# Identity products on TensorE while it waits in norms, router, attention head and behind the GLA heads

**Profiler page.** The page is one execution under the profiler, slowest core; times in us unless marked ns, Lnnn a source line. Parts: engine busy times, 40 slices in busy tenths (PEclk is TensorE's granted clock), DMA queues, the critical chain, the costliest instruction groups (busy, mean ns, idle before and its releaser), DMA issues. The chain is left out here.

```text
span 2726.6 us, 30795 instructions
## 1 busy us (share of the span) xinstructions
PE 2409.9 (88%) x12941; PEld 1647.3 (60%) x12941; DVE 1071.3 (39%) x2322; ACT 612.3 (22%) x1035; POOL 2.2 (0%) x8
## 2 busy tenths in 40 slices
PE   7899999799788899798688998889797879989996
PEld 3488888589666799677654433333486744333432
DVE  3433245466764356527634121111158542111112
ACT  2232244445320345312101100101112111101100
POOL 0000000000000000000000000000000000000000
PEclk9899999899899999899797999999798979999998
DMA  7722133135431445240018999999520068999995
GB/s 280 263 93 93 62 122 110 62 127 183 154 130 56 155 170 186 99 160 32 16 72 362 428 426 429 426 428 387 177 94 14 3 263 354 427 427 427 429 427 237
DMA packets 131558, 599.26 MB, mean 220 GB/s; under 512 B 11724, under 2 KB 24854, under 8 KB 106006
## 3 DMA queue, kind: packets, MB, share of 16 engines
q1 hardware_dynamic: 130000, 591.87, 54.8%
q10 hardware_dynamic: 1414, 5.33, 0.6%
HBM read 594.03 MB, written 3.15 MB: 219 GB/s over the span
## 5 line engine op out<-in xcount | busy, mean ns | idle before, releaser
L138 DVE TENSOR_TENSOR n_w_low<-weights,n_w_high 128x512 fp32r<-128x512 f32 (+1 forms) x376 | 249.9, 667 | 284.7 <-ACT n_w_high L132 284.7
L151 PE MATMUL ps<-n_NH,n_w_high 128*128 128x256 f32 (+1 forms) x1056 | 345.9, 328 | 13.5 <-DVE n_w_low L138 13.4
L151 PE MATMUL ps<-n_NL,n_w_high 128*128 128x256 f32 (+1 forms) x1056 | 344.8, 327 | 0.0
L151 PE MATMUL ps<-n_NH,n_w_low 128*128 128x256 f32 (+1 forms) x1056 | 344.7, 326 | 0.0
L132 ACT ACTIVATE n_w_high<-weights 128x512 fp32r<-128x512 f32 (+1 forms) x376 | 229.5, 614 | 432.1 <-PE ps L151 386.0
L2766 PE MATMUL ps<-more,XT 128*64 128x512 f32 x1120 | 299.3, 599 | 12.9 <-DMA weights<-in_moe_w_up 7.6
L2766 PE MATMUL ps<-weights,XT 128*64 128x512 f32 x928 | 257.3, 600 | 8.5 <-DMA weights<-in_moe_w_up 7.8
L151 PEld LDWEIGHTS ps<-n_NH,n_w_high 128*128 128x128 f32 x1056 | 202.7, 192 | 31.2 <-DVE n_NL L488 13.1
L151 PEld LDWEIGHTS ps<-n_NL,n_w_high 128*128 128x128 f32 x1056 | 202.7, 192 | 16.5
L151 PEld LDWEIGHTS ps<-n_NH,n_w_low 128*128 128x128 f32 x1056 | 202.6, 192 | 16.4
L2766 PEld LDWEIGHTS ps<-more,XT 128*64 128x64 f32 x1120 | 93.7, 138 | 175.4 <-issue 174.7
(11 more groups left out here) (558 smaller groups left out, 3346.4 us busy)
## 6 DMA issues: line engine op xcount, KB each, us to landing
more<-in_moe_w_up SPq DMA_DIRECT2D x38, 2048.0 KB, 32.0
more<-in_moe_w_down SPq DMA_DIRECT2D x38, 2048.0 KB, 28.8
weights<-in_moe_w_gate SPq DMA_DIRECT2D x32, 2048.0 KB, 29.5
more<-in_moe_w_gate SPq DMA_DIRECT2D x32, 2048.0 KB, 31.2
weights<-in_moe_w_up SPq DMA_DIRECT2D x26, 2048.0 KB, 29.8
weights<-in_moe_w_down SPq DMA_DIRECT2D x26, 2048.0 KB, 29.7
weights<-in_w_in SPq DMA_DIRECT2D x20, 2048.0 KB, 8.3
weights<-in_mod_w SPq DMA_DIRECT2D x18, 2048.0 KB, 9.1
```

What stands on the lines that cost most here:

```text
L138: dve.tensor_tensor(low, self.source(q), high.bitcast(F32), ALU.subtract).then_inc(self.low_ready, 1)
L151: ins = pe.matmul(out, a, b, start=(first and i == 0), stop=(last and i == 2))
```

**Starting point.**

| what | value |
|---|---|
| time, median of 3 runs | 2724.44 us (2719.18 to 2730.72) |
| profiled execution, its own time | 2728.47 us |
| its span | 2726.6 us |
| mean granted TensorE clock | 0.944 |
| PE busy | 2409.9 us (88%) |
| DVE busy | 1071.3 us (39%) |
| ACT busy | 612.3 us (22%) |
| HBM read | 594.03 MB, 219 GB/s over the span |

**Task.**

```python
def rms_norm(x):
    xf = x.astype(jnp.float32)
    return (xf * lax.rsqrt(jnp.mean(xf * xf, axis=-1, keepdims=True) + RMS_EPS)).astype(x.dtype)
...
    h = layer_norm(x, ln_in_g, ln_in_b)
    for i in range(DEPTH_2):
        mix = hybrid_mixer(h, w_in[i], ...)
        h = layer_norm(DEEPNORM_ALPHA * h + mix, ln1_g[i], ln1_b[i])
        ffn = hierarchical_moe(h, moe_w_rg[i], moe_b_rg[i], moe_w_re[i], moe_b_re[i],
                               moe_w_gate[i], moe_w_up[i], moe_w_down[i])
        h = layer_norm(DEEPNORM_ALPHA * h + ffn, ln2_g[i], ln2_b[i])
    return h
```

**Change tried.** A helper multiplies the 128x128 identity by itself in fp32, `count` times, into a bank of PSUM that is not read before it is written again. It is called in eight places on TensorE's queue, with counts of 8, 20, 32 or 52.

```diff
--- before.py
+++ after.py
@@ -35,6 +35,7 @@
 EXTRA_SLOTS = 5
 EXPERT_LANDED = STAGE_SEMAPHORES - SLOTS - EXTRA_SLOTS
 LOOP_SLOTS = 6
+AWAKE_SHORT, AWAKE_MIDDLE, AWAKE_LONG = 8, 20, 32
 LOG_FLOOR = 2.0 ** -63
 
 
@@ -68,6 +69,12 @@
         self.n += 1
         ins.then_inc(self.sem, 1)
         self.eng.wait_ge(self.sem, self.n)
+
+
+def keep_awake(pe, S, bank, count):
+
+    for _ in range(count):
+        pe.matmul(S["ps"][:, bank, 0:P], S["ident"][:], S["ident"][:], start=True, stop=True)
 
 
 class Ring:
@@ -464,12 +471,15 @@
 
     def sum(self, pe):
         if self.prepared:
+            keep_awake(pe, self.S, 7, AWAKE_SHORT)
             return
+        keep_awake(pe, self.S, 7, AWAKE_SHORT)
         for d in range(DT):
             pe.wait_ge(self.squares, d + 1)
             ins = pe.matmul(self.S["ps"][:, 0, 0:self.W], self.S["ones"][:], self.N[:, d, :], start=(d == 0),
                             stop=(d == DT - 1))
         ins.then_inc(self.summed, 1)
+        keep_awake(pe, self.S, 7, AWAKE_MIDDLE)
 
     def statistics(self, dve):
         rstd = self.rstd
@@ -1084,6 +1094,7 @@
                                     start=True, stop=True)
                 ins.then_inc(folded, 1)
 
+            keep_awake(pe, S, 0, AWAKE_LONG)
             pe.wait_ge(masks_in, 16)
             for x in range(8):
                 if x:
@@ -1420,6 +1431,7 @@
                 pe.wait_ge(squares, d + 1)
                 ins = pe.matmul(ps[:, 7, 0:T], ones[:], N[:, d, 0:T], start=(d == 0), stop=(d == DT - 1))
             ins.then_inc(summed, 1)
+            keep_awake(pe, S, 6, AWAKE_SHORT)
             for d in range(DT):
                 pe.wait_ge(scaled, d + 1)
                 for a in range(TT):
@@ -1497,6 +1509,8 @@
 
             @block.tensor
             def _(pe):
+                if out is None:
+                    keep_awake(pe, S, 7, AWAKE_LONG)
                 for a in range(TT) if out is None else ():
                     pe.wait_ge(x_ready, a + 1)
                     for d in range(DT):
@@ -2103,6 +2117,7 @@
                         prep.low_products(pe)
                     elif h == 2:
                         prep.gate_products(pe)
+                keep_awake(pe, S, 0, AWAKE_LONG + AWAKE_MIDDLE)
 
             @block.scalar
             def _(act):
```

**After the run.** About level: a run takes 0.32% less time than it did.

| what | before | with the change |
|---|---|---|
| median of 10 runs each | 2727.12 us (2719.18 to 2735.76) | 2715.82 us (2711.49 to 2721.97) |
| ratio to before, 95% interval | | 0.9968 (0.9955 to 0.9980) |
| profiled execution, its own time | 2728.47 us | 2711.97 us |
| its span | 2726.6 us | 2710.1 us |
| mean granted clock | 0.944 | 0.961 |

The account below looks back on a forecast made before the run. The prediction saw work behind TensorE's waits slowed by a half clock. GLA heads 4, router 5 and other places 6 us sum to 15, less about 2 for clocks falling again: 2711 us, 2699 to 2724 in 8 of 10 cases.

Parts of the forecast that it names:

- A dummy takes 0.22 us at full clock: TensorE waits of router and GLA heads: 32 dummies take about 7 us, 52 take 11.4, fitting 9.9 and 13.5 us.
- Behind the GLA heads, 2 us a layer: Attention products behind the GLA heads: about 6 us at half clock, at most 3 us a layer back, 2 counted.
- In the router, 2.5 us a layer: Router's logit products and transposes: 4 us a layer estimated at full clock, 2.5 us a layer counted.
- the thin products: Router logit products: thin products may not hold the clock, so 2.5 us a layer counted instead of 4.
- half of the logits and the transposes: Router: half of the logits' 6.88 us at half clock, plus the transposes, estimated at 4 us.
- An earlier router reaches the end: Experts behind the router: its gain lasts, as weight loads had stopped for want of free buffers, DMA share 0.10.
- The norm ahead of the input projection, 1.5 us back: Norm before the input projection in the first block: dummies there give 1.5 us.
- The second feed-forward, 2.5 us: Start of the second feed-forward: some 6 us run at half clock, 2.5 us come back.
- HGRN2, 1 us, and the remaining norms about 1 us: First GLA block (hgrn2) gives 1 us; the remaining norms give about 1 us together.
- The residual norm between the layers gives nothing: Residual norm between the layers: its 17.4 us wait is too long for 32 dummies, so no gain.
- About 2 us less for clocks that fall again: Whole kernel: about 2 us taken off the 15 us sum for clocks falling again in what is left of waits.
- The strongest way to slower, 52 dummies at half clock: GLA tails: 52 dummies take 22 us against 13.5, losing up to 9 us each; 2736 us; slower by over 0.5%: 0.05.

**Why the prediction was right in its time, and wrong in two of its places.**

The kernel went from 2727.12 to 2715.82 us, ratio 0.9968 (0.9955 to 0.9980). 2711 us were predicted, with about even odds between a gain of more than 0.5% and one within it; it came out within. The main cause of the gain is the one that was forecast: where the dummies reach up to work that sets the end, this work starts at 2.4 instead of 1.2 GHz. The number that shows it best is the start of the second feed-forward, from the read of its sum of squares to a VectorE step behind its first products: 25.25 us before and 22.68 us after, with a granted clock of 0.50 before and 1.00 after; four other kernels without dummies there took 25.22 to 25.24 us, and two others with them 22.68 and 22.69 us. The gain stayed small because in several places the clock fell again between the dummies and the work, in the router in gaps of 1.3 and 1.4 us, and because some dummies stood in the way. Only about 6 us of the gain are traced to places with dummies; the rest stays open.

- *A dummy takes 0.22 us at full clock, so 32 take 7 us and 52 take 11.4 us, and both fit into waits of 9.9 and 13.5 us.* Right: 7.38 and 11.83 us.
- *Behind the GLA heads, 2 us a layer.* Right in size in the profiled pair: to the first results of the attention head 8.50 to 5.60 us in layer 0, of which 0.8 us was lost again behind it, and 6.97 to 5.60 us in layer 1. But this isn't sure. The dummies leave 1.5 us to the barrier's end and 1.1 us to the operands, and the clock fell there in three of six tails in three kernels that have them. In eight tails without them it never stood, and with two more dummies ahead of the barrier and five behind the transposes it stood in both layers of one trace.
- *In the router, 2.5 us a layer.* This step failed. The logits took 6.88 us in both layers, before and after, and with these dummies alone the ratio was 0.9991 (0.9977 to 1.0005). The prediction doubted the thin products, which wasn't the reason: the clock fell around the gaps of 1.3 and 1.4 us that lie before and behind the first transposes. It did so ahead of the logits in five of six routers with these dummies, and 1.2 us into them in the sixth (5.80 us). With eleven more dummies in these gaps the logits took 3.66 us in both layers, the read of the logits came 4.05 us earlier in each, and the ratio was 0.9965 (0.9948 to 0.9982). It is one trace, and in a kernel with no dummies in the router one layer of two had its logits at full clock too (3.77 us). So the estimate of 4 us a layer from "half of the logits and the transposes" fits a router without gaps, and the change doesn't make one.
- *An earlier router reaches the end.* The change didn't test it, as its logits were read no earlier. With the gaps filled, layer 0 kept 2.55 of its 4.05 us at the first gathers of the experts.
- *The norm ahead of the input projection, 1.5 us back.* Wrong in sign. Eight dummies ahead of the sum of squares ran at half clock for 3.75 us, in front of a square that was ready 0.7 us after their start. The sum was read 11.33 us after the first square's start instead of 9.55 us. The second feed-forward's norm lost 1.3 us the same way (4.23 to 5.54 us), which its 2.6 us hide. Without these eights that norm was back at 4.23 us and the other at 10.04 us; the time of the kernel doesn't resolve the difference. The twenty dummies behind the sum ended 5.1 us before the input projection's first product, which found half clock again.
- *The second feed-forward, 2.5 us.* Its start gave 2.6 us, less the 1.3 us.
- *HGRN2, 1 us, and the remaining norms about 1 us.* The first feed-forward alone gave 2.0 us in the profiled pair. HGRN2 gave 0.5 us there, where the clock fell behind its dummies, and 3.4 us with the dummies of the first block alone, where it stood when the first products began.
- *The residual norm between the layers gives nothing.* Right: its dummies start 5.7 us into the wait and end 2.5 us before the transposes. These still took 1.97 us for each group of eight, at half clock.
- *About 2 us less for clocks that fall again.* Too little: in the router alone that took all of the 5 us.
- *The strongest way to slower, 52 dummies at half clock.* Not seen: the tails of the GLA heads began at full clock in all traces.

So the closeness of 2711 us is in part luck: the places with dummies were counted at 13 us and give 6.0 us in the profiled pair, as the router lacks all of its 5 us and the input projection's norm lost 1.3 us in all (1.8 us late, 0.5 us back) instead of gaining 1.5. The rest of the 11.3 us is not attributed. Beside the other kernels the kernel before had medians of 2724.5 and 2724.6 us, about 2.5 us under the 2727.12 us measured beside the change, so the size of the gain is uncertain by as much. Single places alone, timed, stay within the noise: GLA tail 0.9989 (0.9974 to 1.0003), first block 0.9996 (0.9977 to 1.0015).

On the mechanism, the Trainium skill says on the page "TensorE: Matmul & The Clock Gate", section "What's actually happening", that "the default state is throttled, and activity releases the throttle". The traces agree: the granted clock was 0.50 at the start of the second feed-forward where TensorE had waited 5.8 us, and 1.00 where dummies had filled all but 1.3 us of that.

**What to carry to other kernels.**

Work that only keeps the clock up has to reach up to the work it is meant for: look at the gap that is left between its last product and the next one, and at any short burst between, not only at the length of the wait. Don't put it in front of an operand that is about to be ready, above all not at a point where the clock has already fallen, as its own products run at half clock there. Judge each place by its own stretch in several traces, since a few microseconds per place vanish in the spread of the whole.

**What the hardware showed that was not expected.**

- With two gaps of 1.3 and 1.4 us and 1.1 us of transposes between them, the full clock was lost right after 7.4 us of unbroken products, in five of six routers before the logits began and in the sixth 1.2 us into them.
- With equal gaps the clock may fall or stand. Behind the GLA heads the gaps were the same to 0.01 us, and the attention products came 0.22 us apart in one run and 0.43 us in another. The Trainium skill ("TensorE: Matmul & The Clock Gate", section "What's actually happening") calls the number of slow products at a start "run-variable". The traces agree, inside one kernel too: of the 32 records of attention products behind the GLA heads, 28 were slower than at full clock in one layer of the kernel before and 13 in the other.
- The clock also falls or rises where no dummies are near. With dummies in the router alone, a stretch of the RWKV stage ahead of them took 19.35 us in layer 0 instead of 12.69, and with dummies behind the GLA heads alone, the router's logits in layer 1 took 3.77 us instead of 6.88.
- The same instructions take up to 6.5 us more or less before anything differs. The traces of the eight kernels reach the first scaling of the first feed-forward, ahead of all dummies, after 113.3 to 119.8 us. Part of it is one group of products, in the timelines of before and of after:

```profile
23.55 7.19 PE L1158 MATMUL ps<-hf_w,hf_hid 64*128 64x512 f32 x8 [0.69 <-ACT H L335]
```

```profile
23.41 3.70 PE L1169 MATMUL ps<-hf_w,hf_hid 64*128 64x512 f32 x8 [0.69 <-ACT H L342]
```

So a difference of two single spans, 16.5 us here, overstates a gain of 11.3 us by about as much as the two starts differ, 4.6 us.
